# Expert turns in four column strips of 32 tokens, with one strip given to either expert by a register

**Trace summary.** One profiled execution on the slowest core, in us unless ns is written; L12 is line 12 of the kernel. 1 busy time (PEld: TensorE's weight loads), 2 busy tenths in 40 slices (PEclk: granted clock), 3 DMA queues, 4 the chain that ended last, 5 costly groups with the idle time before them and its releaser, 6 DMA issues.

```text
span 2417.4 us, 26381 instructions
## 1 busy us (share of the span) xinstructions
PE 2116.6 (88%) x9382; PEld 1500.0 (62%) x9382; DVE 670.4 (28%) x1133; ACT 592.8 (25%) x985; POOL 675.1 (28%) x392
## 2 busy tenths in 40 slices
PE   8877789999989999999998889997985987777874
PEld 7764568888878877888886766765873322232221
DVE  2328651111052241111025782215443100000002
ACT  2116423333212222333221325444210000000000
POOL 4320024444514443444442422221410100000000
PEclk9997899999999999999998989998976999999998
DMA  7311013332313323332222212201253999999996
GB/s 202 98 57 36 18 61 96 95 95 96 125 51 92 107 79 111 98 95 95 96 96 85 86 53 58 65 27 35 70 232 131 424 426 427 426 426 427 426 426 263
DMA packets 159433, 387.53 MB, mean 160 GB/s; under 512 B 17631, under 2 KB 89951, under 8 KB 131712
## 3 DMA queue, kind: packets, MB, share of 16 engines
q1 hardware_dynamic: 146336, 366.52, 40.7%
q10 hardware_dynamic: 7664, 11.64, 1.8%
q0 software_dynamic: 5360, 8.41, 0.9%
HBM read 381.79 MB, written 15.73 MB: 164 GB/s over the span
## 4 chain that ended last, share of the span: by engine, by line
PE 61%; DMA 17%; DVE 11%; issue 7%; POOL 2%; ACT 1%; SPq 0%; POOLq 0%; DVEq 0%; ACTq 0%
PE ps L1653 17%; PE ps L1655 16%; PE ps L1654 16%; DMA wexp<-l_expert 16%; PE ps L2055 5%; POOL wlo L945 2%; PE ps L1992 1%; DVE hres L1089 1%; DVE qkm L1362 1%; DVE attn L1179 1%; DVE nmax L1169 1%; PE ps L1927 1%; PE ps L1949 1%; PE ps L1973 1%; DMA xg<-x2d,nowi 1%
## 5 line engine op out<-in xcount | busy, mean ns | idle before, releaser
L945 POOL TENSOR_TENSOR wlo<-wraw,whi 128x1024 fp32r<-128x1024 f32 (+2 forms) x244 | 571.3, 2346 | 1008.1 <-ACT whi L595 1007.5
L1653 PE MATMUL ps<-xhi,whi 128*128 128x512 f32 x1152 | 455.9, 396 | 6.4 <-DVE xlo L1068 2.7
L1654 PE MATMUL ps<-xlo,whi 128*128 128x512 f32 x1152 | 452.1, 392 | 0.0
L1655 PE MATMUL ps<-xhi,wlo 128*128 128x512 f32 x1152 | 452.0, 392 | 0.0
L595 ACT CAST whi<-wraw 128x1024 fp32r<-128x1024 f32 (+2 forms) x244 | 245.6, 1014 | 641.3 <-PE ps L1655 604.5
L2055 PE MATMUL ps<-wexp,mx 128*64 128x512 f32 x1152 | 280.4, 635 | 86.9 <-DMA wexp<-l_expert 85.7
L2055 PEld LDWEIGHTS ps<-wexp,mx 128*64 128x64 f32 x1152 | 95.3, 145 | 270.8 <-issue 268.9
L1653 PEld LDWEIGHTS ps<-xhi,whi 128*128 128x128 f32 x1152 | 218.7, 190 | 56.4 <-issue 11.9
L1655 PEld LDWEIGHTS ps<-xhi,wlo 128*128 128x128 f32 x1152 | 218.5, 190 | 46.5
L1654 PEld LDWEIGHTS ps<-xlo,whi 128*128 128x128 f32 x1152 | 218.7, 190 | 45.2
L1022 POOL COPY nowi<-idx 128x1 uint32 (+1 forms) x37 | 7.0, 188 | 546.4 <-DVE ybuf L1625 482.2
(11 more groups left out here) (345 smaller groups left out, 2458.4 us busy)
## 6 DMA issues: line engine op xcount, KB each, us to landing
wexp<-l_expert SPq DMA_DIRECT2D x216, 1024.0 KB, 25.0
wraw<-ffn_w_gate SPq DMA_DIRECT2D x88, 256.0 KB, 2.9
wraw<-ffn_w_up SPq DMA_DIRECT2D x88, 256.0 KB, 3.0
wraw<-ffn_w_down SPq DMA_DIRECT2D x44, 512.0 KB, 3.5
wraw<-w_in SPq DMA_DIRECT2D x36, 512.0 KB, 3.6
wraw<-attn_w_qkv SPq DMA_DIRECT2D x24, 512.0 KB, 7.9
wraw<-conv_w_in SPq DMA_DIRECT2D x96, 128.0 KB, 2.2
wraw<-attn_w_o SPq DMA_DIRECT2D x8, 512.0 KB, 3.6
```

The source lines that it names most:

```text
L945: pool.tensor_tensor(l, wraw[:, s, :, 0:cols], h.bitcast(F32), ALU.subtract).then_inc(w_lo, 1)
L1653: pe.matmul(dst, ahi, bhi, start=start, stop=False)
L1654: pe.matmul(dst, ahi, blo, start=False, stop=False)
L1655: return pe.matmul(dst, alo, bhi, start=False, stop=stop)
```

**Old kernel.**

| what | value |
| --- | --- |
| median of 3 runs | 2419.68 us (2414.17 to 2421.17) |
| profiled execution | 2419.17 us, span 2417.4 us |
| TensorE matmul busy | 2116.6 us (88%) |
| VectorE, ScalarE, GpSimd busy | 670.4, 592.8, 675.1 us |
| chain that ended last | PE 61%, DMA 17%, DVE 11%, issue 7% |
| part of the chain in fetches of expert weights | 16% |
| expert matmuls, `wexp,mx` and `wexp,mhT` | x1152, 280.4 us, and x576, 130.7 us |
| gates of the experts (one for each turn) | x18 |
| fetches of expert weights | x216 of 1024 KB, 25.0 us to landing |

**Reference program.**

```python
g_idx = jnp.argmax(g_logits, axis=-1)
e_in = jnp.take_along_axis(e_logits, g_idx[:, None, None], axis=1)[:, 0]
top_v, top_i = lax.top_k(e_in, TOP_K_EXPERT)          # 2 of 8
...
def expert_block(args):                               # e: the rows' expert
    xb, e = args
    return (jax.nn.silu(xb @ w_gate[e]) * (xb @ w_up[e])) @ w_down[e]
```

**Change tried.** Experts n and n+16 share a turn now, in place of 2n and 2n+1, and the one that needs more strips of 32 rows is called heavy. The 128 columns are four strips of 32: strip 1 is the light expert's, strips 2 and 3 are the heavy one's, and strip 0 is given to either by a register that selects the tile of weights. So a pair has 64 and 64 rows, or 96 for the heavy expert where the light one needs one strip. What does not fit makes units of 64 as before. A pass is four matmuls in place of two. Further parts: the router's logits are made with the 36 outputs as rows (24 matmuls of 512 columns in place of 96 of 36) and transposed; ranks take fewer, wider matmuls; the eight selection steps are made in four wide operations. In the first block the transposes of the rotated queries and keys go between the products of the next group, the first scores go into the last group, and the norm, the transposes and the projection of the attention's output go on by token tile, with GpSimd taking part of the scaling.

```diff
...
+        def scaled_o(b, h0, h1):
+
+            o = otok[:, b, h0 * P:h1 * P].rearrange("p (h e) -> p h e", e=P)
+            r = orstd[:, b * HEADS + h0:b * HEADS + h1].unsqueeze(2).to_broadcast([P, h1 - h0, P])
+            return o, o, r
...
-                load_experts(0, 1)
+                load_experts(EXPERTS // 2, 0)
...
+            def exps(u):
+                nk = (u // HEADS + 1) * P
+                act.wait_ge(max_ready, u + 1)
+                if u >= 2:
+                    act.wait_ge(a_ready, u - 1)
+                for c in range(2):
+                    act.activation(prob[:, u % 2, c, 0:nk], ps[:, 2 * (u % 2) + c, 0:nk], ACT.Exp,
+                                   bias=nmax[:, u % 2, c:c + 1],
+                                   accum_out=lsum[:, u % 2, c:c + 1]).then_inc(exp_done, 1)
...
+            def keep_turned_o(b):
+                for half in range(2):
+                    act.wait_ge(on_turned, 2 * b + half + 1)
+                    act.activation(xhi[:, 4 * half:4 * half + 4, b * P:(b + 1) * P],
+                                   ps[:, 2 * b + half, :].rearrange("p (c n) -> p c n", c=4),
+                                   ACT.Identity, scale=gsub[:, 1:2]).then_inc(oh_ready, 1)
+
+            for u in range(4):
+                exps(u)
+            act.wait_ge(w_used, 24)
+            act.copy(vtok[:, 2:4, BANKF:D], ps[:, 6:8, :]).then_inc(v_kept, 1)
...
+                if 4 <= k < U1:
+                    exps(k)
+                if k in (4, 6, 8, 10):
+                    split()
+                if k == 12:
+                    act.wait_ge(rope_done, 4)
+                    act.wait_ge(rel_stored, 16)
+                    split(dst=wo_hi[0])
...
+            keep_turned_o(0)
             split(dst=wo_hi[2])
...
+            for b in range(1, TILES):
+                keep_turned_o(b)
...
+            extra_splits(wo_hi[0:2], wo_lo[0:2])
+            pool.wait_ge(orecip, 1)
+            pool.wait_ge(o_kept, 3 * HEADS)
+            pool.tensor_tensor(*scaled_o(0, 4, 8), ALU.mult).then_inc(on_pool, 1)
+            for b in range(1, 3):
+                pool.tensor_tensor(*scaled_o(b, 0, 8), ALU.mult).then_inc(on_pool, 1)
+            extra_splits(wo_hi[2:4], wo_lo[2:4])
...
                 if k >= 3:
                     keep_o(k - 3)
+                if k == U1 - 1:
+                    dve.wait_ge(o_sq, 3 * HEADS)
+                    run(dve.tensor_scalar(oss[:, 0:3 * HEADS], oss[:, 0:3 * HEADS], 1.0 / P, LN_EPS, ALU.mult, ALU.add), oms)
+                if k == U1:
...
-            lg = ps[:, 0, 0:TILES * ROUTE].rearrange("p (t n) -> p t n", n=ROUTE)
+            run(dve.tensor_copy(lgT[0:ROUTE, :], ps[0:ROUTE, 0, :]), Count(logits_kept))
+            dve.wait_ge(logits_turned, 1)
+            lg = ps[:, 1, 0:TILES * ROUTE].rearrange("p (t n) -> p t n", n=ROUTE)
...
+            whole(need, None, (strip - 1.0) / (2 * strip), (c_, 1.0, 1.0 / strip, ALU.max, ALU.mult))
+            run(dve.tensor_tensor(first_heavy, need[:, lo16], need[:, hi16], ALU.is_ge))
+            run(dve.memset(first_heavy[:, 0:1], 1.0))
...
+            run(dve.scalar_tensor_tensor(wider, needh, 2.5, needl, ALU.is_ge, ALU.mult))
+            run(dve.tensor_tensor(needl, wider, first_heavy, ALU.mult))
+            run(dve.tensor_scalar(needh, wider, -float(strip), float(HALFB), ALU.mult, ALU.add))
+            run(dve.scalar_tensor_tensor(cap[:, lo16], needl, float(HALFB), needh, ALU.mult, ALU.add))
...
+            sr = Count(sel_ready)
+            n8 = TOP * TILES
+            to8 = lambda v: v.rearrange("p k t -> p (k t)")
+            run(dve.tensor_tensor(same[:, :, :], iota[:, 0:PAIRS].unsqueeze(1).to_broadcast([P, n8, PAIRS]),
+                                  to8(RR(15)).unsqueeze(2).to_broadcast([P, n8, PAIRS]), ALU.is_equal))
+            for m in range(2):
+                run(dve.tensor_tensor(blk1[:, :, m, :], same[:, :, :],
+                                      tokid[:, m * n8:(m + 1) * n8].unsqueeze(2).to_broadcast([P, n8, PAIRS]), ALU.mult))
...
+                run(dve.tensor_tensor(sel[:, k * TILES:(k + 1) * TILES, :], iota[:, :].unsqueeze(1).to_broadcast([P, TILES, P]),
+                                      rs[:, 12, k, :].unsqueeze(2).to_broadcast([P, TILES, P]), ALU.is_equal), sr)
...
+            pairs = be[one, 0:EXPERTS].rearrange("p (n h) -> p h n", h=2)
+            run(dve.scalar_tensor_tensor(pairs[:, 0, :], first_heavy[one, :], float(hx), iota[one, lo16], ALU.mult, ALU.add))
...
-            sr = Count(sel_ready)
-            for n in range(TOP * TILES):
-                k, t = divmod(n, TILES)
-                if n >= 2:
-                    dve.wait_ge(sel_used, n - 1)
-                run(dve.tensor_scalar(sel[:, n % 2, :], iota[:, :], rs[:, 12, k, t:t + 1], None, ALU.is_equal))
-                for m in range(2):
-                    run(dve.tensor_scalar(blk1[:, n % 2, m, :], iota[:, 0:PAIRS], rs[:, 15, k, t:t + 1],
-                                          tokid[:, (k * TILES if m else 0) + t:(k * TILES if m else 0) + t + 1],
-                                          ALU.is_equal, ALU.mult), sr if m else step)
             dve.wait_ge(slots_full, 1)
...
-                    if p < 3:
-                        mm.then_inc(tile_full, 1)
+                        if p < 3 and m == len(mine) - 1:
+                            mm.then_inc(tile_full, 1)
+                        if turn_next and (p, m) in ((0, 3), (0, 7), (1, 3)):
+                            turn_next(2 * p + m // 4 + 1)
...
+            def turn_rotated(q):
+                pe.wait_ge(rope_done, q + 1)
+                for c in range(4):
+                    for t in range(TILES):
+                        mm = pe.transpose(ps[:, 4 * (q % 2) + c, t * P:(t + 1) * P],
+                                          qk[:, q % 2, t, c * P:(c + 1) * P], ident[:, :])
+                mm.then_inc(qk_turned, 1)
+
+            def first_scores(u):
+                if u == 0:
+                    pe.wait_ge(acc_free, 5)
+                if u in (0, 2):
+                    scores(u)
+                    scores(u + 1)
+
+            for g in range(6):
+                if g == 1:
+                    pe.wait_ge(rel_kept, 1)
+                if g >= 2:
+                    pe.wait_ge(acc_free, g - 1)
+                token_group(between=lambda u: turn_rotated(g - 1) if 1 <= g <= 4 and u == 1 else first_scores(u) if g == 5 else None)
+                free.add()
...
+            def turn_o(b):
+                pe.wait_ge(exp_done, 2 * U1)
+                pe.wait_ge(at_ready, U1)
+                if b == 3:
+                    pe.wait_ge(o_kept, U1)
+                for half in range(2):
+                    if b == 3:
+                        pe.wait_ge(on_ready, 1)
+                    elif b == 0 and half == 0:
+                        pe.wait_ge(on_front, 1)
+                    else:
+                        pe.wait_ge(on_pool, b + 1)
+                    for h in range(4 * half, 4 * half + 4):
+                        mm = pe.transpose(ps[:, 2 * b + half, (h % 4) * P:(h % 4 + 1) * P], otok[:, b, h * P:(h + 1) * P], ident[:, :])
+                    mm.then_inc(on_turned, 1)
+
+            turn_o(0)
+            row_sums(xhi, xlo, DC, list(zip(wo_hi, wo_lo)), halves=(0, 1), turn_next=turn_o,
+                     ready=lambda k, t: pe.wait_ge(ol_ready, 2 * t + k // 4 + 1))
...
+            for k in range(DC):
+                mm = three(ps[0:ROUTE, 0, :], rwhi[:, k, :], rwlo[:, k, :], xhi[:, k, :], xlo[:, k, :], k == 0, k == DC - 1)
+            mm.then_inc(logits_full, 1)
+            pe.wait_ge(logits_kept, 1)
             for t in range(TILES):
-                tok = slice(t * P, (t + 1) * P)
-                for k in range(DC):
-                    mm = three(ps[:, 0, t * ROUTE:(t + 1) * ROUTE], xhi[:, k, tok], xlo[:, k, tok],
-                               rwhi[:, k, :], rwlo[:, k, :], k == 0, k == DC - 1)
-            mm.then_inc(logits_full, 1)
+                mm = pe.transpose(ps[:, 1, t * ROUTE:(t + 1) * ROUTE], lgT[0:ROUTE, t * P:(t + 1) * P], ident[0:ROUTE, 0:ROUTE])
+            mm.then_inc(logits_turned, 1)
...
+            every = both[:, :, :].rearrange("p t e -> p (t e)")
+            pe.matmul(ps[:, 2, 0:TILES * EXPERTS], before, every, start=True, stop=False)
+            pe.wait_ge(counted, 1)
+            pe.matmul(ps[:, 2, EXPERTS:2 * EXPERTS], ones, both[:, 0, :], start=False, stop=False)
+            pe.matmul(ps[:, 2, 2 * EXPERTS:TILES * EXPERTS], ones, upto[:, 1:3, :].rearrange("p t e -> p (t e)"), start=False, stop=True)
+            pe.matmul(ps[:, 3, 0:EXPERTS], ones, upto[:, 3, :], start=True, stop=True).then_inc(ranks_full, 1)
...
-            rows_of = (slice(0, HALFB), slice(HALFB, P))
-
-            def expert_pass(bank, stat, k, chunks, s, at, inc=False):
-
-                for half in range(2):
-                    mm = pe.matmul(ps[rows_of[half], bank, :], stat[:, k, rows_of[half]],
```

(206 more changed lines are left out.)

84 lines of the change are left out of this document (24 added, 60 removed).

**After the run.** Run time went down by 4.4%.

The changed kernel takes 2309.68 us (median, 2308.44 to 2321.09) against 2420.22 us before: a ratio of 0.9555, with a 95% interval of 0.9525 to 0.9586. In a second measurement, beside one of the experiments, it took 2317.23 us against 2420.42 us, a ratio of 0.9571 (0.9549 to 0.9592).

What follows compares the result with a forecast made beforehand. The prediction took the expert turns to be bound by the fetch of weights. From 2420 us it took 61 (turns), 13 (router) and 20 (first block), added 10 (four strips): about 2336 us, range 2305 to 2395.

Steps and rivals of the forecast that it cites:

- 16 turns likeliest, -61 us: Expert turns: overflowing experts fit into 96 rows, so 18 turns become 16 (17 nearly as likely), -61 us.
- A turn is bound by the fetch of weights: Expert turns: twelve 1 MB tiles take 30.4 us a turn, TensorE busy about 24 us, so faster matmuls gain nothing.
- Four strips cost 10 us, for weight loads and the register: Expert turns: four strips load weights more often and read an address from a register; 10 us added.
- Only two strips overlap, 2540 us, the strongest way to slower: Expert turns: sixteen records of 3.67 us become thirty-two in twice the time, TensorE bounds turns, about 2540 us; slower 0.14.
- The first block gives 20 us: First block: transposes between products fill some of TensorE's 18 idle us, projection partly overlaps the 25 us after attention; -20 us.
- The router gives 13 us: Router, before the turns: 24 logits matmuls at half clock take about 10 us, lists gain a little; -13 us.

**Why the prediction was right, and which of its terms were off.**

The main cause is that two expert turns fell away, 18 to 16, and that a turn costs what its twelve fetches of 1 MB cost, some 30 us, as long as TensorE needs less than that. With the third strip alone taken away, so that pairs are split 64 and 64 rows, 18 turns came back and the kernel took 2376.25 us in place of 2309.68 to 2317.23 us; in the traces two turns are 61.4 us. The rest is 32.4 us in the first block (that part alone, on the kernel before: 2386.57 us against 2418.94 us) and 14.6 us in the router (stretch of 62.0 us to 47.4 us; read from the traces, no run has that part alone), less 4.1 us by which 18 turns of the new kind are longer (below). Together that is 104.3 us; the two measurements have 110.5 and 103.2 us. The forecast was 2336 us, the time is 2309.68 us, inside the range of 2305 to 2395 us.

- **16 turns likeliest, -61 us: right.** The argument was that the overflow moved so few rows in the last turn (0.06 MB) that the experts above 64 rows would fit into 96. Those 0.06 MB were the seventeenth turn's; the eighteenth had 0.01 MB, so the argument holds all the more. The gate, which runs once in a turn, runs 16 times now, and the turns take 57.6 us less: 61.4 us for the two turns, less some 4 us. That the partners would have at most 32 rows was a guess, with 17 turns given nearly the same chance, so luck has a part in it. Only the count of turns confirms it; the traces show the rows of a turn, not of each expert.
- **A turn is bound by the fetch of weights: right.** With 16 transposes more in each turn, the turns took 1.9 us more in all, which the first turn alone explains. With half of the bytes fetched they fell to 23.1 us each and the kernel to 2205.47 us.
- **Four strips cost 10 us, for weight loads and the register: right in direction, too large.** With 18 turns in both, the changed kernel without its third strip takes 552.05 us for them and the kernel before 547.95 us: 4.1 us more, for strips, register, new pairs and order together. The cost is not seen in the matmuls behind a fetch: 32 records of strips of 32 columns, 8 of them with an address from the register, take 3.67 us, as 16 of strips of 64 did. Where it arises stays open. TensorE's spare time was also taken for smaller than it is: 6 us were forecast, partly in waits for the gate, and it is 7.4 us.
- **Only two strips overlap, 2540 us, the strongest way to slower: did not happen.** Four records start together. The Trainium skill, page "TensorEngine Tiling (Array Packing)", section "Theoretical Speedup", has a factor of up to 4 where the small dimension is at most 32. The trace agrees: twice as many records in the same 3.67 us as with two strips.
- **The first block gives 20 us: right in direction, 12 us too small.** The term came from TensorE's 18 idle us in the six groups and an overlap after attention. It left out the largest single wait, 11.4 us between the groups and attention, in which TensorE stood still until ScalarE had done six weight splits that stood ahead of the first exponentials in its order, the last one held up by a fetch. The change moves them behind, and the wait is gone from the trace. The transposes between the products gave 12.2 us (with them put back the first scores began that much later), and the output's scaling by token tile removed a wait of 10.5 us.
- **The router gives 13 us: right, 14.6 us.** The logits were priced at half clock throughout, 10 us; they took 8 us, since the clock rose on the way (below).

The terms that were off all err to the same side: 12 us in the first block, 6 us for the strips, 2 us in the router. That is 20 of the 26 us between forecast and time; the rest is within the 7 us by which the changed kernel's two medians differ.

**What to carry to other kernels.**

Where a loop is bound by fetches of fixed size, count its iterations first: each one that falls away saves a whole fetch, here some 30 us, while a faster or slower engine inside changes nothing until it uses up the spare time (7.4 us here). Look for the longest single wait at the seam between two stages, and check what stands in the waiting engine's program order ahead of the first piece that the next stage needs: six splits that were needed only later held up TensorE for 11.4 us.

**What the runs showed of the hardware.**

Four matmuls on strips of 32 columns, against two tiles of weights, run at the same time as fully as two on strips of 64: 32 records in 3.67 us in place of 16. A strip's next record starts 0.42 us after the start of the one before (1.06 - 0.64 us in the timeline), so 32 one after another would be 13.4 us by estimate.

The granted clock changed in the middle of the changed kernel's router logits: it was 0.50 from 1761.66 to 1766.33 us and 1.00 from 1766.66 to 1769.19 us. TensorE had waited before them (3.82 us before the last transposes and 1.52 us after them). The timeline (start us, us, engine, line, operation):

```profile
...
1765.91 0.63 PE L1756 MATMUL ps<-xlo,rwhi 128*36 128x512 f32 x1
1766.33 0.49 PE L1757 MATMUL ps<-xhi,rwlo 128*36 128x512 f32 x1
1766.66 0.39 PE L1755 MATMUL ps<-xhi,rwhi 128*36 128x512 f32 x1
1766.89 0.39 PE L1756 MATMUL ps<-xlo,rwhi 128*36 128x512 f32 x1
...
```

The records start 0.43 us apart at first, which is 512 columns at 1.2 GHz, and 0.23 us apart from 1766.66 us on, close to 512 at 2.4 GHz. In the kernel before, after waits of the same length, 96 narrow matmuls (36 columns each) kept TensorE busy for 20.64 of 21.00 us at the same place, and the granted clock was 0.50 over the whole stretch; why it did not rise there is not shown. So the wide form was not only fewer instructions: half of its matmuls also ran at the higher clock.
